# The experts' permuted row copy: made on chip by GpSimd and stored as whole rows

## What was changed

GpSimd copies each tile of 128 tokens into one of the four slots of the second ring, with the columns permuted; SyncE stores that slot as 128 whole rows of 4 KB. The slots have a semaphore each: from the fifth tile on, GpSimd waits until the slot's earlier store has landed. The copies stand in GpSimd's program before the gather of expert 0. The waits for the finished copy move: SyncE waits before it loads the second ring, VectorE no longer does, and GpSimd waits on four semaphores where it waited on one.

```diff
-        pieces_out = st.sem("pieces_out")
+        pieces_out, permuted = [st.sem(f"pieces_out{i}") for i in range(4)], st.sem("x_permuted")
...
+        def wait_pieces(en):
+            for out_ in pieces_out:
+                en.wait_ge(out_.sem, 16 * NT // 4)
+
...
                 if e == SEVEN[0]:
                     for q in range(4):
                         sp.wait_ge(used.sem, used_at(e - 1, 4 * q + 4))
+                        if q == 0:
+                            wait_pieces(sp)
                         load_quarter(e, q)
...
                 if e == 0:
                     for t in range(NT):
-                        for a in range(4):
-                            sp.dma_start(x_rows[t * P:(t + 1) * P, 256 * a:256 * a + 256].rearrange("p (b i) -> p b i", b=KD),
-                                         X[:, t, :].rearrange("p (b a i) -> p a b i", a=4, b=KD)[:, a, :, :]
-                                         ).then_inc(*pieces_out.up(16))
+                        sp.wait_ge(permuted.sem, t + 1)
+                        sp.dma_start(x_rows[t * P:(t + 1) * P, :],
+                                     second[:, t % 4, :, :].rearrange("p x c -> p (x c)")).then_inc(*pieces_out[t % 4].up(16))
...
-                    ve.wait_ge(pieces_out.sem, 4 * 16 * NT)
...
+            gp.wait_ge(*zeroed.now())
+            for t in range(NT):
+                if t >= 4:
+                    gp.wait_ge(pieces_out[t % 4].sem, 16 * (t // 4))
+                to = second[:, t % 4, :, :].rearrange("p x c -> p (x c)").rearrange("p (a b i) -> p a b i", a=4, b=KD)
+                gp.tensor_copy(to, X[:, t, :].rearrange("p (b a i) -> p a b i", a=4, b=KD)).then_inc(*permuted.up())
             gp.wait_ge(*rows_out)
             gp.wait_ge(picked.sem, 2)
             gather(0)
...
-                        gp.wait_ge(pieces_out.sem, 4 * 16 * NT)
+                        wait_pieces(gp)
```

## What the kernel has to compute

```python
def expert_choice_moe(x, w_router, w_gate_up, w_down):
    B, S, _ = x.shape
    cap = CAPACITY_FACTOR * S // N_EXPERTS
    aff = jax.nn.softmax((x @ w_router).astype(jnp.float32), axis=-1)
    gates, idx = lax.top_k(jnp.swapaxes(aff, 1, 2), cap)
    ...
    xs = x[bi, idx]
    g, u = jnp.split(jnp.einsum('becd,edf->becf', xs, w_gate_up), 2, axis=-1)
    out = jnp.einsum('becf,efd->becd', jax.nn.silu(g) * u, w_down) * gates[..., None].astype(x.dtype)
    return jnp.zeros_like(x).at[bi, idx].add(out)
```

## Baseline

| what | before |
|---|---|
| median of three runs | 3749.16 us (3747.47 to 3751.22) |
| the profiled execution, time | 3749.92 us |
| the profiled execution, span | 3748.2 us |
| TensorE busy | 3631.9 us (97%) |
| VectorE busy | 2296.3 us (61%) |
| GpSimd busy | 616.8 us (16%) |
| packets under 512 B | 117088 of 335984 |
| mean granted TensorE clock | 0.993 |

### Profiler output for the unedited kernel

How to read it: one execution, slowest core, us unless ns; L and a number is a source line. 1 busy time by engine, 2 the same in 40 slices (tenths; PEclk the granted TensorE clock), 3 DMA queues, 4 the chain that set the end, 5 groups by cost and what they waited for, 6 DMA issues and landing times. The chain is left out here.

```text
span 3748.2 us, 80669 instructions
## 1 busy us (share of the span) xinstructions
PE 3631.9 (97%) x35036; PEld 2094.5 (56%) x35036; DVE 2296.3 (61%) x3959; ACT 1056.5 (28%) x2260; POOL 616.8 (16%) x787
## 2 busy tenths in 40 slices
PE   8999999999999999999999999998999989999997
PEld 5565856677675744545554555554444454555553
DVE  2233333676666645356668777774577878777774
ACT  2343323443443411036531000003353421000003
POOL 3242001110111012100000222210122200222210
PEclk9999999999999999999999999999999999999999
DMA  5101101000001052120059999997211259999996
GB/s 116 29 29 42 30 18 57 19 14 20 13 20 34 16 180 74 22 57 12 18 177 331 389 369 352 359 353 248 85 35 33 108 188 326 395 365 355 359 360 225
DMA packets 335984, 584.17 MB, mean 156 GB/s; under 512 B 117088, under 2 KB 192512, under 8 KB 335632
## 3 DMA queue, kind: packets, MB, share of 16 engines
q1 hardware_dynamic: 319120, 529.72, 40.3%
q0 software_dynamic: 10752, 34.61, 3.7%
q10 hardware_dynamic: 5760, 14.68, 1.1%
HBM read 522.32 MB, written 56.62 MB: 154 GB/s over the span
## 5 line engine op out<-in xcount | busy, mean ns | idle before, releaser
L4503 PE MATMUL bank<-ring,m_hidden_T 128*128 128x512 f32 x1024 | 449.5, 595 | 0.7 <-DVE m_hidden_T L4916 0.7
L4503 PEld LDWEIGHTS bank<-ring,m_hidden_T 128*128 128x128 f32 x1024 | 191.4, 190 | 238.9 <-issue 228.1
L4521 PE MATMUL bank<-ring,m_chosen 128*32 128x256 f32 x3328 | 194.8, 387 | 9.3 <-DVE m_chosen L4899 9.3
L5088 POOL DMA_INDIRECT m_picked<-x_rows,m_pieces x104 | 104.6, 1005 | 536.0 <-DVE m_spare L4923 256.8
L4521 PE MATMUL bank<-X,m_chosen 128*32 128x256 f32 x3328 | 189.1, 379 | 0.0
L4503 PE MATMUL bank<-ring,m_picked_T 128*128 128x512 f32 x384 | 167.9, 593 | 2.4 <-ACT m_picked_T L4672 2.4
L1683 PE MATMUL bank<-hnT,first_block 128*128 128x320 f32 (+3 forms) x512 | 167.7, 478 | 0.7 <-PEq L104 0.7
L4521 PEld LDWEIGHTS bank<-ring,m_chosen 128*32 128x32 f32 x3328 | 106.7, 112 | 99.4 <-issue 23.9
L4521 PEld LDWEIGHTS bank<-X,m_chosen 128*32 128x32 f32 x3328 | 107.5, 110 | 72.1
L4685 ACT ACTIVATE m_hidden<-m_junk 128x512 f32<-128x512 f32 x26 | 16.4, 632 | 455.1 <-DVE m_junk L4946 455.1
L1683 PEld LDWEIGHTS bank<-hnT,first_block 128*128 128x128 f32 x512 | 94.5, 190 | 54.4 <-issue 11.7
(11 more groups left out here) (695 smaller groups left out, 7598.5 us busy)
## 6 DMA issues: line engine op xcount, KB each, us to landing
ring<-in_moe_w_gate_up SPq DMA_DIRECT2D x90, 2048.0 KB, 12.1
ring<-in_moe_w_down SPq DMA_DIRECT2D x256, 512.0 KB, 7.1
ring<-in_moe_w_gate_up SPq DMA_DIRECT2D x96, 512.0 KB, 9.7
m_second_ring<-in_moe_w_gate_up SPq DMA_DIRECT2D x14, 2048.0 KB, 14.5
first_block<-in_w_in SPq DMA_DIRECT2D x23, 512.0 KB, 3.9
w_block<-in_w_in SPq DMA_DIRECT2D x19, 512.0 KB, 3.9
mix<-X SPq DMA_DIRECT2D x16, 512.0 KB, 2.6
x_rows<-X SPq DMA_DIRECT2D x64, 128.0 KB, 4.6
```

The source lines that it names most:

```text
L4503: m = pe.matmul(banks[j][:, :], lhsT[:, (i % 8) * P:(i % 8 + 1) * P], ring[:, i, j, :], start=i % 8 == 0, stop=i % 8 == KD - 1)
L4521: m = pe.matmul(bank[QUARTER * c4:QUARTER * c4 + QUARTER, 256 * r:256 * r + 256], tokens_(j)[:, QUARTER * r:QUARTER * r + QUARTER], fours[ ...
L5088: gp.indirect_dma_start(xg[:, 256 * q:256 * q + 256], None, x_rows.rearrange("t (a d) -> (t a) d", a=4), bass.IndirectOffsetOnAxis(ap=piec ...
```

## Measured

Change in run time: +0.19%.

The changed kernel takes 3756.82 us (median of twelve runs, 3754.05 to 3760.74) against 3750.28 us for the kernel before in the same sessions: a ratio of 1.0019, 95% interval 1.0010 to 1.0028. It is slower by 6.5 us.

What follows compares the result with a forecast made beforehand. TensorE was taken to set the end, fed by VectorE's routing and the weights' queue. Per layer +10, less 4.7, less 2.7, clock cancelling, gave about +3; two layers +6 us: 3755 us, range 3742 to 3769.

Steps and rivals of the forecast that it cites:

- a late gather: First gather and expert 0, each layer: GpSimd's copies, 2 us each, delay them about 10 us (7 to 14).
- a wait at expert 2 that goes: TensorE at expert 2: weights come sooner, so its wait for token sums, 4.7 us a layer, disappears.
- a wait absorbed: TensorE's wait for VectorE's hidden rows: 2.7 us a layer of the delay is absorbed by VectorE's lead.
- a clock that cancels: TensorE's clock: the new stall at expert 0 costs about what the slow 20 us at 0.83 after expert 2's stall did.
- A store issued behind the loads lands about 14 us later: SyncE's queue: store 0, issued no earlier than 1942.67 behind 12 MB of weights, takes 14.0 us; copy 4 starts near 1958.
- Weights of expert 1 start some 35 us sooner: SyncE's queue: eight large stores take about 12 us, not 54.83, so weights for experts 1 and 2 start some 35 us sooner.
- The way to the other side: Copies near 1 us, gather only 7 us late, no clock dip at experts 0 or 2: about 3740 us; faster given 0.2.

## Looking back

### Why the prediction was right, and where its terms were not

**The main cause.** The kernel became 6.5 us slower because the gather of expert 0's tokens, the first gather of each layer and on the path that starts expert 0, now stands in GpSimd's program behind copies 4 to 7, which wait until stores 0 to 3 have landed, and these follow 12 MB of weights on the same queue. The gather went out 6.3 us (layer 0) and 7.5 us (layer 1) later. With the gather put between copies 3 and 4, and nothing else altered, the kernel took 3741.9 us where the changed one took 3756.8 us and the kernel before 3749.1 us in its session: the order of one instruction is worth about 14 us and decides between gain and loss.

**The forecast of 3755 us** was a sum per layer of a late gather (+10), a wait at expert 2 that goes (-4.7), a wait absorbed (-2.7) and a clock that cancels (0), so about +3 a layer and +6 in all; 6.5 us were measured. The mechanism was right; that the size is so close is partly luck, since two errors in the sum nearly cancel. The steps:

- *A store issued behind the loads lands about 14 us later, so copy 4 starts near 1958 us.* Right: 15.4 us after its issue at 1940.8, copy 4 at 1956.2 in a layer that began 1.2 us earlier.
- *2 us for a copy, so the gather is 10 us late.* Mis-sized. The row it was taken from (2.87 us) has two inputs; a copy took 1.04 us, and the pace was set by the landings, one every 1.2 us. The gather was late by 6.3 and 7.5 us.
- *2.7 us absorbed by VectorE's lead.* Wrong: the row was misread. That wait, for rows that VectorE makes, is not at expert 0: it belongs to expert 15, at 2580.7 and 2593.9 us of the span, and 2.5 us of it are there after the change too. A total over a window of 700 us says nothing about the place. About 0.2 us a layer were absorbed. This error and the one before it nearly cancel, which is luck: 10 less 2.7 is 7.3, and 6.3 and 7.5 were measured. TensorE's timeline before, at expert 15:

```profile
2580.71 0.66 PE L4496 MATMUL bank<-ident,m_hidden 128*128 128x128 f32 x4 [0.39 <-DVE m_hidden L4974]
...
2593.93 0.66 PE L4496 MATMUL bank<-ident,m_hidden 128*128 128x128 f32 x4 [2.26 <-DVE m_hidden L4974]
```

- *The wait of 4.7 us at expert 2 goes.* Right: TensorE's wait before the second product of expert 2 went, and from the start of expert 1 to that product the changed kernel gained 4.9 and 4.8 us. But the reason, that the weights come sooner, is only half of it. In the kernel before, with its old stores and nothing but the gather held back, the same wait vanished too, and that kernel took 3753.9 us, ratio 1.0015 (1.0006 to 1.0024) to the 3749.1 us of the kernel before. There a late TensorE needed no early weights, so in the changed kernel the faster stores removed no wait that the delay would not have removed. They pay when the gather is not held: with it between copies 3 and 4, VectorE had its sums ready 135.4 us after the layer's first product, 5.7 us earlier than before.
- *Weights of expert 1 start some 35 us sooner.* Mis-sized: in layer 0 their first load is issued 55.6 us after the layer's first product, before 77.8 us, so 22 us sooner; it now waits for a free slot and not for the queue.
- *The clock cancels.* Right. From the first transpose to expert 1 the new stall cost another 2.8 and 3.0 us (6.6 to 9.5 us late, and 7.7 to 10.7). At expert 2 the second product, which had run 6.56 and 5.88 us after its stall, took 3.64 us: 2.9 and 2.2 us back.
- *The way to the other side: copies near 1 us, a gather only 7 us late, no slow clock at expert 0, and 3740 us.* It came half true. The copies took 1.04 us, the gather was 6.3 and 7.5 us late, and the slow second product of expert 2 went; but the clock did fall at expert 0, which is the 2.8 and 3.0 us above.

**What was not foreseen** is a price of the whole-row stores. When all eight are queued as the gather goes out, it takes 8.4 and 7.8 us to TensorE's first transpose instead of 5.7 and 5.3. That was measured with whole rows stored straight from X, without copies and without the permutation: this kernel took 3746.3 us, ratio 0.9995 (0.9986 to 1.0004) to the kernel before. In the changed kernel the price hardly shows (6.0 and 5.5 us): when the late gather goes out, stores 0 to 3, and the loads ahead of them, have landed, and only the last four stores are under way, each landing 4.4 us after its issue in layer 0. That the queued stores slow the gather was not tested by itself.

**What stays open.** With the gather between copies 3 and 4, the first 48 product records of expert 0 still run 1.7 and 2.2 us longer than in the kernel before, after waits of 0.6 and 2.9 us for the gather; what would keep the clock up there was not tried.

### What to carry to other kernels

Put what starts the next stage ahead of anything in the same engine's program that waits for a transfer: here GpSimd stood idle for 32.8 us with the gather behind that wait, and the wait for a landing included all that stood ahead in the store's queue. Before a wait in the profile is booked as a gain, look when it happens, and whether a delay elsewhere in the same change would hide it anyway: two effects that hide the same 4.7 us count once. The 128-byte pieces whose issue took 55 us cost little here, and large stores in their place can stand in the way of a transfer that counts.

### What the runs showed of the hardware

GpSimd copied 128x1024 floats, in runs of 32 with the order permuted, in 1.04 us. Where such a copy begins under a VectorE count that reads two operands from SBUF, the count of 128x128 takes 1.10 to 1.20 us instead of 0.34 us. That was seen with stores 0 to 3 issued after the first eight loads, so that copies 4 to 7 fall into the routing; that kernel took 3750.8 us, ratio 1.0004 (0.9995 to 1.0013) to the kernel before. In the changed kernel the same four copies meet counts that read one operand from PSUM, and those keep their time: 743 ns for 128x512, before 746 ns. The groups of counts by shape in that stretch of the changed kernel (1955.5 to 1961 us):

```profile
L4773 DVE SCALAR_TENSOR_TENSOR m_junk<-bank,m_aff_tiles,ones 128x512 f32<-128x512 f32 x4 | 2.9, 743 | 0.0
L4773 DVE SCALAR_TENSOR_TENSOR m_junk<-bank,m_aff_tiles,ones 128x128 f32<-128x128 f32 x5 | 1.6, 342 | 0.0
```

The Trainium skill, "GPSIMD Engine Reference", section "1. Specifications", says that GpSimd shares its SBUF interfaces with VectorE and contends with VectorE instructions that have two SBUF inputs; the traces agree, with the 0.34 and 1.20 us just named.

A store's time to land follows its place in the queue: 15.4 us behind 24 loads, 10.7 us behind eight, and 4.4 us for the last four stores of the changed kernel, which are issued one by one with the loads landed. The Trainium skill, "DMA: Bandwidth & Descriptors", section "Queues, rings and completion order", says that a ring's descriptors are consumed in order on each engine, and these landings agree.

TensorE's clock fell after some short stalls and not after others. In the changed kernel the eight transposes after the wait of 6.7 us took 1.94 us at a granted clock of 0.50, the lower of its two levels (1.2 and 2.4 GHz); in the kernel before they took 1.07 us at 1.00. With the gather between copies 3 and 4, a wait of 0.6 us ahead of expert 0 was followed by 22.53 us for 48 product records, at a granted clock of 0.84 and 0.82 (1960 to 1970 us); in layer 1 of the kernel before a wait of 0.9 us was followed by 20.84 us, the full rate.
